# Gates between the two expert stages laid out by key group and key

### What does this kernel compute?

```python
e1 = jnp.take_along_axis(i1, top_p // PEER_TOPK, axis=-1)
e2 = jnp.take_along_axis(i2, top_p % PEER_TOPK, axis=-1)
experts = (e1 * PEER_NKEYS + e2).reshape(t, hk)
gates = jax.nn.softmax(top_s, axis=-1).reshape(t, hk)
...
pre = jnp.einsum('td,tkd->tk', xb, u_tab[eb])
act = jax.nn.gelu(pre) * gb
return jnp.einsum('tk,tkd->td', act, v_tab[eb])
```

### What does the change do?

The tensor in DRAM that carries the gates from one stage to the other has its dimensions in another order. Before it was [token part, first key, second key, 32 tokens]; after it is [key group, first key, token part, 4 keys, 32 tokens]. A store went out in rows of 16 KB for each first key, and goes out in 32 runs of 512 bytes for each; a load came in as 20 runs of 512 bytes for each first key, and comes in as one run of 10 KB. The bytes, the number of stores and loads, their order and their waits are as they were.

```diff
+GATE_KEYS = 4
@@ experts_up, SyncE
-                                sp.dma_start(d.gates[part].rearrange("p e t -> p (e t)"),
-                                             spread[:, part % 2].rearrange("p e t -> p (e t)")
+                                sp.dma_start(d.gates[:, :, part].rearrange("g p c t -> p g (c t)"),
+                                             spread[:, part % 2].rearrange("p (g c) t -> p g (c t)", c=GATE_KEYS)
                                              ).then_inc(spread_stored[part % 2], 16)
@@ experts_down
-    C, PART = 4, 32
+    C, PART = GATE_KEYS, 32
@@ experts_down, SyncE
-                        sp.dma_start(gate[:, n % 2], d.gates[:, :, C * n:C * n + C, :].rearrange("t p c k -> p t c k")
-                                     ).then_inc(g_in[n % 2], 16)
+                        sp.dma_start(gate[:, n % 2].rearrange("p t c k -> p (t c k)"),
+                                     d.gates[n].rearrange("p t c k -> p (t c k)")).then_inc(g_in[n % 2], 16)
@@ hybrid_block
-    d.gates = scratch("gates_dram", [dense // 32, d.NK, d.NK, 32])
+    d.gates = scratch("gates_dram", [d.NK // GATE_KEYS, d.NK, dense // 32, GATE_KEYS, 32])
```

### What did one profiled run look like?

How to read it: one execution, slowest core, us unless ns; L and a number is a source line. 1 busy time by engine, 2 the same in 40 slices (tenths; PEclk the granted TensorE clock), 3 DMA queues, 4 the chain that set the end, 5 groups by cost and what they waited for, 6 DMA issues and landing times. The chain is left out here.

```text
span 3206.2 us, 40002 instructions
## 1 busy us (share of the span) xinstructions
PE 2893.5 (90%) x15015; PEld 2388.1 (74%) x15015; DVE 2310.0 (72%) x4099; ACT 1213.8 (38%) x2462; POOL 1424.7 (44%) x1095
## 2 busy tenths in 40 slices
PE   6988988988699897999999999994599999999996
PEld 3345545543699897999999999994487787877875
DVE  1073363532199499989889898874899999999997
ACT  2122123211111223777877877871222222222222
POOL 1030000000178447555545555553466676666764
PEclk9989899799899998999999999997799999999998
DMA  5000001011111147999989989997999999999996
GB/s 155 1 20 20 0 1 53 1 59 46 59 35 33 63 151 251 325 349 345 352 338 336 367 323 347 369 352 300 349 382 377 366 380 381 370 384 365 373 387 246
DMA packets 309202, 754.27 MB, mean 235 GB/s; under 512 B 22848, under 2 KB 133440, under 8 KB 306448
## 3 DMA queue, kind: packets, MB, share of 16 engines
q0 software_dynamic: 111104, 403.02, 33.8%
q1 hardware_dynamic: 196848, 344.50, 30.3%
q10 hardware_dynamic: 1056, 4.19, 0.3%
HBM read 659.35 MB, written 92.27 MB: 234 GB/s over the span
## 5 line engine op out<-in xcount | busy, mean ns | idle before, releaser
L1630 POOL DMA_INDIRECT v_rows<-in_peer_v,row_numbers x384 | 610.7, 1590 | 377.3 <-DVE y L1694 245.4
L1325 PE MATMUL expert_pre<-h2T,uT_hi 128*128 128x320 f32 x4096 | 679.8, 315 | 61.2 <-DVE uT_lo L1510 32.3
L1423 POOL DMA_INDIRECT u_rows<-in_peer_u,row_numbers x384 | 539.1, 1404 | 434.3 <-DVE row_weights L1527 377.9
L1325 PEld LDWEIGHTS expert_pre<-h2T,uT_hi 128*128 128x128 f32 x4096 | 621.9, 192 | 66.1 <-DVE uT_lo L1510 35.3
L1736 PE MATMUL expert_out<-v_hi,w_hi 128*128 128x512 f32 x1280 | 503.0, 393 | 90.8 <-DVE w_lo L1673 90.8
L1694 DVE SCALAR_TENSOR_TENSOR y<-v_rows,row_weights,y 128x1024 f32<-128x1024 f32 x384 | 488.0, 1278 | 65.7 <-DMA v_rows<-in_peer_v,row_numbers 48.4
L1736 PE MATMUL expert_out<-v_lo,w_hi 128*128 128x512 f32 x1280 | 501.0, 391 | 0.0
L1736 PE MATMUL expert_out<-v_hi,w_lo 128*128 128x512 f32 x1280 | 500.7, 391 | 0.0
L1527 DVE CUSTOM_DVE_ANT_0 u_rows<-u_rows,h_rows_kept 128x1024 f32<-128x1024 f32 x384 | 469.1, 1248 | 5.6 <-DMA u_rows<-in_peer_u,row_numbers 5.6
L1736 PEld LDWEIGHTS expert_out<-v_hi,w_hi 128*128 128x128 f32 x1280 | 241.9, 189 | 149.3 <-DVE w_lo L1673 99.2
L1325 PE MATMUL expert_pre<-h2T,uT_lo 128*128 128x320 f32 x2048 | 343.4, 309 | 0.0
(11 more groups left out here) (264 smaller groups left out, 4274.4 us busy)
## 6 DMA issues: line engine op xcount, KB each, us to landing
u_chunk<-in_peer_u_turned SPq DMA_DIRECT2D x128, 512.0 KB, 7.0
v_chunk<-in_peer_v SPq DMA_DIRECT2D x128, 512.0 KB, 9.7
acts_dram<-expert_acts SPq DMA_DIRECT2D x128, 320.0 KB, 5.0
gates_dram<-pick_memory SPq DMA_DIRECT2D x20, 2048.0 KB, 10.8
acts_times_gates<-acts_dram SPq DMA_DIRECT2D x128, 320.0 KB, 10.7
gates_group<-gates_dram SPq DMA_DIRECT2D x32, 1280.0 KB, 18.7
wq_tile<-in_peer_wq SPq DMA_DIRECT2D x16, 512.0 KB, 3.9
w_qkv<-in_w_in SPq DMA_DIRECT2D x12, 512.0 KB, 7.2
```

What stands on the lines that cost most here:

```text
L1325: last = nc.tensor.matmul(pre[:, (2 * c + half) % 4, 0:WIDTH], part[:, c % 2, k], m.h2T[:, t, k, HALVES[half]], start=n == 0, stop=n == le ...
L1423: pool.indirect_dma_start(rows[:, k % RING], None, d.peer_u, bass.IndirectOffsetOnAxis(ap=m.row_of[:, f, slot:slot + 1], axis=0)).then_inc ...
L1630: pool.indirect_dma_start(rows[:, k % ROW_RING], None, d.peer_v, bass.IndirectOffsetOnAxis(ap=m.row_of[:, f, slot:slot + 1], axis=0)).then ...
```

### What were the times without the change?

| what | before |
|---|---|
| time, median of 3 runs (lowest to highest) | 3202.5 us (3191.48 to 3211.82) |
| the profiled execution: its time, its span | 3208.04 us, 3206.2 us |
| busy: TensorE, VectorE, ScalarE, GpSimd | 90%, 72%, 38%, 44% |
| DMA packets, bytes | 309202, 754.27 MB |
| first and last store of gates | 1314.1 and 2172.8 us |
| first and last load of gates | 2211.4 and 3112.0 us |
| 1700 to 1900 us (first stage): TensorE busy, DMA share | 192.22 of 200 us, 0.91 |
| 2400 to 2700 us (second stage): TensorE busy, DMA share | 291.54 of 300 us, 1.03 |
| between the stages: TensorE idle in one piece | 70.5 us, until 2277.78 us |
| mean granted TensorE clock | 0.95 |

### What happened to the run time?

Change in run time: +3.4%.

The changed kernel took 3313.85 us (median of 4 runs, 3305.39 to 3325.01) against 3207.16 us before (median of 4 runs): a ratio of 1.034, 95% interval 1.0285 to 1.0394. It is slower by 107 us. The profiled execution after took 3311.62 us, with a span of 3309.8 us; the one before had 3206.2 us.

What follows compares the result with a forecast made beforehand. The prediction took TensorE to bound both stages, busy 96% and 97%. From 3202.5 us it added 80 us for 20 stores and took off 22 us for second stage and gap: about 3260 us, range 3170 to 3380 us.

Steps and rivals of the forecast that it cites:

- That the change costs time, and why: First stage: stores of gates share a queue with loads of u, next to no slack, so store growth reaches TensorE 20 times.
- How much a store grows: First stage: each store of gates in short runs was to take 3 to 10 us longer, likeliest 5.
- How much of it reaches TensorE: First stage: 4 us of each store's growth was to reach TensorE, +80 us over 20 stores.
- What the second stage gives back: Second stage: shorter loads of gates were to give back some 12 us of waits for gates, gathered rows and VectorE.
- What the gap between the stages gives back: Between the stages: 10 us of TensorE's 70.5 us idle was to come back, where the first load of gates competes.
- The sum: Whole kernel: 3202.5 + 80 - 22, about 3260 us.
- The other side: Short runs cost stores almost nothing; second stage and gap give back up to 40 us: 3165 us; 0.24 for over 1% faster.

### Why was the prediction right in its direction and short in its size?

The main cause of the measured 107 us: each of 20 stores of gates, 2 MB in runs of 512 bytes, keeps the queue that also brings the chunks of `u` busy for longer (17.5 us to landing in place of 10.8 us), chiefly because the DMA engines serve more of the gathers in between. The next chunk comes later than the double buffer can cover, TensorE idles, and it then works for some microseconds at half its clock. With the same stores issued from ScalarE's queue the kernel took 3183.8 us in place of 3313.9 us, and the first stage 1104.4 us in place of 1233.0 us.

- **That the change costs time, and why.** The prediction said that the loads of `u` stand behind the stores with next to no slack, so that a longer store reaches TensorE about 20 times. That was right. With the queue of the stores alone changed, the waits of ScalarE for `u` fell from 157.0 to 22.0 us.
- **How much a store grows.** It was estimated at 3 to 10 us, likeliest 5, from the time in which a load with equally short runs landed, less what was taken for queueing and for the gathers. It grew by 6.7 us. The packets of the trace put only 2.0 us of it on the short runs themselves; the engines' time for the gathers during a store rose by 5.3 us, from 1.5 to 6.9 us. So the gathers, which were counted as a reason for less, are most of the growth, and the size was partly luck.
- **How much of it reaches TensorE: the step that failed.** The term was 4 us for each of 20 stores, +80 us in all. TensorE's idle time in the first stage did grow by 77.9 us, 3.9 us for each. That agreement is two errors that cancel: 4 of 5 us were to get through, and 3.9 of 6.7 us did. And the term took idle time as the whole cost, with nothing for the clock. After an idle time the granted clock was 0.50 where it had been 1.00, and 16 matmuls took 4.64 us in place of 2.56 us; over the stage TensorE's busy time rose from 1066.65 to 1101.39 us for the same matmuls. The term measured 112.6 us: 77.9 us idle and 34.7 us at a lower clock. It was too small by 32.6 us, about the part that wasn't thought of.
- **What the second stage gives back.** 12 us were forecast and 8.7 us measured (903.7 to 895.0 us). TensorE's wait for VectorE went from 20.3 to 12.7 us. With the long loads alone, and stores as before, the kernel took 3192.6 us against 3207.1 us, and its second stage 895.3 us. The forecast saw the gain in VectorE's shorter wait for gates, and that is not shown: with short stores and loads in packets of 2 KB that wait was 2.4 us in place of 16.7 us, and the second stage still took 903.2 us. What makes the gain stays open.
- **What the gap between the stages gives back.** 10 us were forecast and nothing came: 70.4 us before, 71.5 us after, and 69.3 to 71.5 us in every kernel that was run. The first load of gates is not what sets the end here. VectorE first adds 20 blocks of gathered rows. In the changed kernel it waited 18.8 us for `y` and 15.1 us for gathered rows in this time, and never for gates, and it was busy for 36 to 37 us of the gap in every kernel.
- **The sum.** +80 - 22 = +58 us were forecast; +112.6 - 8.7 + 1.1 = +105.0 us were measured in the three stages. The range of 3170 to 3380 us held the time, but the likeliest case was too low by 54 us: 47 us by these terms (32.6 in the first stage, 11.1 in the gap, 3.3 in the second stage), and most of the rest because the sum started at 3202.5 us, where the kernel before has a median of 3207.16 us over 4 runs.
- **The other side** was that short runs cost a store almost nothing, with 3165 us as the outcome (3202.5 less 40 us is 3162.5 us). They cost each DMA engine 7.1 us for a store against 5.1 us with long runs. For the kernel that is next to nothing where the stores have a queue of their own: the first stage was 1104.4 us with short runs and 1102.3 us with long ones. It isn't in a queue with a load behind the store that has to be there on time.

### What carries over to other kernels?

A transfer that is in no hurry shouldn't stand ahead of one that is, in the same queue: before its runs are changed, give it another queue or cut it into pieces that are shorter than the lead of the buffer behind it. Here that turned a loss of 3.4% into a gain of 0.8% (another queue), or into no loss (four pieces). And when a wait of TensorE is priced, add what it runs slower afterwards: each microsecond of idle time came here with 0.45 us more of busy time (34.7 to 77.9 us).

### What did the runs show of the hardware that wasn't expected?

- What runs of 512 bytes cost the DMA engines themselves: 78,128 packets of such stores took 15.7% of 16 engines over 860 us, 28 ns for each, against 11.2% for the same bytes in rows of 16 KB.
- A queue with short runs gets less of the engines beside another queue. For each 4 KB packet of the gathers, a store of gates moved 14 KB in packets of 16 KB, 4.8 KB in packets of 2 KB and 3.4 KB in packets of 512 bytes. Gathers were not always there to be served, so these are shares of the traffic and not the length of a turn.
- The cost in the shared queue does not follow the number of runs: stores of 4,096 runs of 512 bytes made the first stage 112.6 us longer, stores of 1,024 runs of 2 KB made it 72.4 us longer.
- The issue of a load behind a store of 4,096 runs itself took 6.3 to 14.8 us; behind one of 1,024 runs of 2 KB it took at most 2.1 us.
- The loads' gain is not one of run length alone. The second stage took 892.3 to 895.3 us with loads in runs of 10 KB, and 903.7 and 907.2 us with runs of 512 bytes that lie 2 MB apart. It took 903.2 us with packets of 2 KB, and 888.9 us with runs of 512 bytes that lie 2 KB apart. The last two were each seen in one kernel, and why was not tried.
- Runs of 512 bytes that lie side by side in DRAM, for neighbouring partitions, were moved in packets of 2 KB: 82,484 packets between 2420 and 3100 us in place of 128,364.
